# Expert units of tiles 2 and 3: one gather of joined u and v rows, batches of four, sums kept in PSUM

**Profiler page.** How to read it: one execution, slowest core, us unless ns; L and a number is a source line. 1 busy time by engine, 2 the same in 40 slices (tenths; PEclk the granted TensorE clock), 3 DMA queues, 4 the chain that set the end, 5 groups by cost and what they waited for, 6 DMA issues and landing times.

```text
span 1812.6 us, 17347 instructions
## 1 busy us (share of the span) xinstructions
PE 1392.1 (77%) x4200; PEld 726.4 (40%) x4200; DVE 1262.7 (70%) x3058; ACT 319.9 (18%) x956; POOL 1132.0 (62%) x1036
## 2 busy tenths in 40 slices
PE   7999956787778889899798575767676667686666
PEld 3466744444344545455444232323232323232222
DVE  1102329898678898988849777777777678777763
ACT  3002312131122223332202111111111111111002
POOL 0000016687777567677747777777777677777773
PEclk9999876898999899999899788988888888888888
DMA  7523029899999999999998999999999999999997
GB/s 263 176 72 149 1 78 395 299 375 381 409 409 409 370 335 382 392 351 370 400 399 314 374 376 376 382 369 401 388 403 395 344 364 410 389 397 368 353 388 263
DMA packets 171977, 610.41 MB, mean 337 GB/s; under 512 B 19767, under 2 KB 30135, under 8 KB 167268
## 3 DMA queue, kind: packets, MB, share of 16 engines
q0 software_dynamic: 147456, 536.94, 77.3%
q1 hardware_dynamic: 24420, 72.40, 10.9%
HBM read 606.61 MB, written 6.06 MB: 338 GB/s over the span
## 4 chain that ended last, share of the span: by engine, by line
DVE 31%; PE 29%; DMA 18%; issue 16%; POOL 4%; ACT 1%; DVEq 1%; POOLq 0%; SPq 0%; ACTq 0%
DMA arena<-in_peer_v,eidx 13%; PE bank L1120 10%; DVE arena L1464 10%; PE bank L876 6%; DVE arena L1470 5%; POOL arena L592 4%; DMA arena<-in_peer_u,eidx 3%; PE bank L979 3%; PE bank L874 2%; PE bank L1019 2%; DMA arena<-in_w_out 2%; PE bank L928 1%; DVE arena L1308 1%; DVE arena L1251 1%; PE bank L966 1%
## 5 line engine op out<-in xcount | busy, mean ns | idle before, releaser
L1120 PE MATMUL bank<-arena 128*128 128x512 f32 x1536 | 845.4, 694 | 325.2 <-DMA arena<-in_peer_v,eidx 211.1
L592 POOL DMA_INDIRECT arena<-in_peer_u,eidx x512 | 554.6, 1083 | 456.4 <-DVE eidx L1366 261.5
L1464 DVE CUSTOM_DVE_ANT_0 arena<-arena 128x1024 f32<-128x1024 f32 x512 | 620.1, 1226 | 171.1 <-DMA arena<-in_peer_u,eidx 151.5
L592 POOL DMA_INDIRECT arena<-in_peer_v,eidx x512 | 576.0, 1125 | 206.9 <-issue 139.4
L1120 PEld LDWEIGHTS bank<-arena 128*128 128x128 f32 x1536 | 315.5, 219 | 745.5 <-issue 627.1
L646 ACT ACTIVATE arena<-bank 128x512 f32<-128x512 f32 (+6 forms) x174 | 75.4, 441 | 762.8 <-PE bank L1031 221.8
L1470 DVE SCALAR_TENSOR_TENSOR arena<-arena,wgt 128x1024 f32<-128x1024 f32 x128 | 164.5, 1285 | 26.1 <-DMA arena<-in_peer_v,eidx 24.8
L1019 PEld LDWEIGHTS bank<-arena 128*128 128x128 f32 x768 | 130.4, 217 | 81.3 <-issue 60.4
L1019 PE MATMUL bank<-arena 128*128 128x128 f32 (+1 forms) x768 | 149.3, 341 | 14.7 <-DMA arena<-in_peer_sub_keys 13.2
L808 ACT ACTIVATE arena<-arena,wgt 128x128 f32<-128x128 f32 x384 | 115.7, 387 | 21.6 <-DVE wgt L1490 21.6
L876 PE MATMUL bank<-arena 128*128 128x512 f32 x256 | 110.4, 593 | 1.1 <-ACT arena L668 1.1
(11 more groups left out here) (138 smaller groups left out, 926.8 us busy)
## 6 DMA issues: line engine op xcount, KB each, us to landing
arena<-in_peer_w_q SPq DMA_DIRECT2D x24, 1024.0 KB, 8.1
arena<-in_w_in SPq DMA_DIRECT2D x10, 1024.0 KB, 5.1
arena<-in_w_out SPq DMA_DIRECT2D x2, 4096.0 KB, 22.2
arena<-in_peer_u,eidx POOLq DMA_INDIRECT x512, 7.1
arena<-in_peer_v,eidx POOLq DMA_INDIRECT x512, 7.0
arena<-in_w_out SPq DMA_DIRECT2D x8, 512.0 KB, 9.1
bias_copies<-bias_rows SPq DMA_DIRECT2D x1, 3840.0 KB
arena<-in_peer_sub_keys SPq DMA_DIRECT2D x24, 128.0 KB, 9.7
```

Source lines behind the costliest of these rows:

```text
L592: g.indirect_dma_start(ring[:, j % RING, :], None, table, bass.IndirectOffsetOnAxis(eidx[:, slot, j:j + 1], 0)).then_inc(sems[j % RING], 16)
L1120: ins = mm(ps[c][:, :], diag[:, pe_rows(j), :], v_ring[:, j % RING, c * 512:(c + 1) * 512], start=j == 0, stop=j == TOPK - 2)
L1464: v.tensor_tensor_reduce(r, r, hx_of(t), 1.0, 0.0, ALU.mult, ALU.add, hdot[:, slot % 2, j:j + 1]).then_inc(s_dot, 1)
```

**Starting point.**

| | us |
|---|---|
| device time, median of 3 runs | 1824.53 (1821.33 to 1826.34) |
| device time of the profiled execution | 1814.38 |
| its span | 1812.6 |
| PE busy | 1392.1 (77%) |
| DVE busy | 1262.7 (70%) |
| POOL busy | 1132.0 (62%) |
| ACT busy | 319.9 (18%) |
| bytes moved by DMA | 610.41 MB, mean 337 GB/s |
| of these by POOL's queue (the gathers) | 536.94 MB in 147456 packets |

**Computes.**

```python
x = x + jnp.concatenate([o_diff, o_nsa], axis=-1) @ w_out[l]
x = x + peer_ffn(rms_norm(x, norm_ffn_g[l]), ...)
return rms_norm(x, final_norm_g)

def peer_ffn(x, w_q, sub_keys, u, v):
    ...
    q = (xc @ w_q).reshape(PEER_CHUNK, PEER_HEADS, 2, PEER_DKEY // 2)
    s = jnp.einsum('chpk,hpnk->chpn', q, sub_keys).astype(f32)
    sv, si = lax.top_k(s, PEER_TOPK)
    ...                                   # e: 16 experts of each token and head
    gate = jax.nn.softmax(cv, axis=-1)
    h = jax.nn.gelu(jnp.einsum('cd,chkd->chk', xc, u[e]).astype(f32))
    return jnp.einsum('chk,chkd->cd', (gate * h).astype(xc.dtype), v[e])
```

**Change tried.** The host lays `u` and `v` side by side as `peer_uv`, so that one row of 8 KB holds both rows of an expert. Units 0 to 15 stay as they are. From unit 16 on (GU = 16), a unit issues 16 gathers of double rows into sixteen slots of 8 KB. After each four dots DVE computes the arguments of four weights, ACT makes four weights and three diagonals, PE adds three `v` halves and DVE adds the fourth to x two dots later. The PE sums stay in two PSUM banks for each tile until its last unit, and are added to x once. A slot is free for the next unit when its `v` half has been used. Unit 16 also fetches the last `v` rows of unit 15 by the old way.

```diff
--- before.py
+++ after.py
...
@@ -59,6 +59,9 @@
 RING = 8
 VD = TOPK // 4
 VP = TOPK - VD
+BATCH = 4
+ENTRY_ROWS = ((0,), (1,), (2,), (4,), (5,), (6,), (8,), (9, 10))
+ROWS_AT = (36, 44, 52, 60, 68, 84, 92, 100, 108, 116, 124, 164, 132, 140, 148, 156)
 GELU_C, GELU_S = 0.044715, 0.7978845608028654
 
 
...
         v_ring = at(132, RING, D)
-        hx = [at(164, 1, D), at(168, 1, D), at(68, GT, D)]
+        hx = [at(164, D), at(168, D), at(76, D), at(80, D)]
         hxT = [at(172, KD, P), at(172, KD, P), at(172, KD, GT * P)]
         qT = at(180, 2, GT * P)
         diag = at(182, VP, P)
+        rows_uv = [at(k, 2 * D) for k in ROWS_AT]
+        diag_uv = at(17, 2 * (BATCH - 1), P)
         s_sb = at(190, 2, P)
         s_cut = at(191, P)
         cand = at(191.5, 256)
         cand_cut = at(192.5, 256)
         onehot = at(191.5, 512)
         picked = at(193.5, 512)
-        g_fin = at(76, D)
+        g_fin = at(20, D)
 
         w2v = sb("w2v", [P, 2, HD])
         hid = sb("hid", [P, 4, 2 * N_CMP])
...
+        cube = sb("cube", [P, BATCH])
+        arg = sb("arg", [P, 2, BATCH])
+        gated = sb("gated", [P, 2, BATCH])
+        th_uv = sb("th_uv", [P, 2, BATCH])
+        wgt_uv = sb("wgt_uv", [P, 2, BATCH])
...
@@ -437,6 +450,12 @@
 
         def dense_steps(g):
             return attention_steps(g) + POST[g]
+
+        def sum_banks(t):
+            return ps[4:6] if t == NT - 1 else ps[6:8]
+
+        def batches(n):
...
                         v_gather(n - 1, (slot - 1) % 4, j, not second or j >= RING)
 
+            def row_free(n, j):
+
+                if isinstance(n, int) and n == GU:
+                    if j == 0:
+                        g.wait_ge(s_hx, NT)
+                        turn()
+                    elif 7 <= j < 12:
+                        g.wait_ge(s_dot, TOPK * (GU - 1) + min(10 + 2 * (j - 7), TOPK))
+                        turn()
+                    elif j >= 12:
+                        last = RING + 2 * (j - 12) + 1
+                        if on_dve(last):
+                            g.wait_ge(s_vdv, VD * (n - 1) + (last // 4 + 1))
+                            turn()
+                            last -= 1
+                        g.wait_ge(s_vmm, VP * (n - 1) + (pe_rows(last) + 1))
+                        turn()
+                elif on_dve(j):
+                    g.wait_ge(s_vdv, VD * n + (j // BATCH + 1 - VD))
+                    turn()
+                else:
+                    g.wait_ge(s_vmm, VP * n + (pe_rows(j) + 1 - VP))
+                    turn()
+
+            def row_gather(n, slot, j):
+
+                g.indirect_dma_start(rows_uv[j], None, uv_d,
+                                     bass.IndirectOffsetOnAxis(eidx[:, slot, j:j + 1], 0)).then_inc(s_row[j], 16)
+
+            def unit_uv(n, slot):
+
+                g.wait_ge(s_prep, n + 1)
+                turn()
+                for j in range(TOPK):
+                    if isinstance(n, int) and n == GU and j < RING:
+                        v_gather(n - 1, (slot - 1) % 4, 2 * j, True)
+                        v_gather(n - 1, (slot - 1) % 4, 2 * j + 1, True)
+                    row_free(n, j)
+                    row_gather(n, slot, j)
+
             for n in range(GU):
                 unit(n, n % 4)
-            with g.Fori(GU // 4, NU // 4) as quad:
+            for n in range(GU, GU + 4):
+                unit_uv(n, n % 4)
+            with g.Fori(GU // 4 + 1, NU // 4) as quad:
                 for s in range(4):
-                    unit(quad * 4 + s, s)
-            for j in range(TOPK):
-                v_gather(NU - 1, (NU - 1) % 4, j, True)
+                    unit_uv(quad * 4 + s, s)
 
         @block.scalar
         def _(act):
...
                         act.activation(diag[:, pe_rows(j), :], ident, ACT.Copy,
                                        scale=wgt[:, slot % 2, j:j + 1]).then_inc(s_dg, 1)
 
+            def weights_uv(n, b):
+
+                act.wait_ge(s_arg, 2 * batches(n) + (2 * b + 2))
+                act.activation(th_uv[:, b % 2, :], arg[:, b % 2, :], ACT.Tanh, scale=GELU_S).then_inc(s_th_uv, 1)
+                act.wait_ge(s_th_uv, batches(n) + (b + 1))
+                for r in range(BATCH):
+                    one = gated[:, b % 2, r:r + 1]
+                    ins = act.activation(wgt_uv[:, b % 2, r:r + 1], th_uv[:, b % 2, r:r + 1], ACT.Identity, scale=one,
+                                         bias=one)
+                ins.then_inc(s_w_uv, 1)
+                act.wait_ge(s_w_uv, batches(n) + (b + 1))
+                if not (isinstance(n, int) and n == GU and b < 2):
+                    act.wait_ge(s_vmm, n * VP + (BATCH - 1) * (b - 1))
+                for r in range(BATCH - 1):
+                    act.activation(diag_uv[:, (b % 2) * (BATCH - 1) + r, :], ident, ACT.Copy,
+                                   scale=wgt_uv[:, b % 2, r:r + 1]).then_inc(s_dg, 1)
+
             def unit(n, slot, k, w, dense, prep):
 
+                old = isinstance(n, int) and n < GU
...
@@ -1121,6 +1202,19 @@
                              start=j == 0, stop=j == TOPK - 2)
                 ins.then_inc(s_vmm, 1)
 
+            def v_sum_uv(n, slot, j):
+
+                t = GROUPS[NG - 1][slot % 2]
+                opens = isinstance(n, int) and n < GU + GT and j == 0
+                closes = isinstance(n, int) and n >= NU - GT and j == TOPK - 2
+                if opens:
+                    pe.wait_ge(s_hxT, 2 * NT)
+                pe.wait_ge(s_dg, n * VP + (pe_rows(j) + 1))
+                for c in range(2):
+                    ins = mm(sum_banks(t)[c][:, :], diag_uv[:, (j // BATCH % 2) * (BATCH - 1) + j % BATCH, :],
+                             rows_uv[j][:, D + c * 512:D + (c + 1) * 512], start=opens, stop=closes)
+                ins.then_inc(s_vmm, 1)
+
             def unit(n, slot, k, g, dense, prep):
                 start_head = prep and (g < NG - 1 or slot % 2 == 0)
                 if dense and n + 2 in FIRST_UNIT:
...
+                            v_sum(n - 1, (slot - 1) % 4, j)
+                        elif not (isinstance(n, int) and n in (0, GU)) and j < BATCH:
+                            v_sum_uv(n - 1, (slot - 1) % 4, TOPK - BATCH + j)
                     if prep and j == J_SCORES:
                         scores(n + 2, slot, k, P * len(GROUPS[g]))
                     if dense and (n, j) in places:
                         step(*places[(n, j)])
+                    if isinstance(n, int) and n == GU:
+                        if j < RING:
+                            for row in (2 * j, 2 * j + 1):
+                                if not on_dve(row):
+                                    v_sum(n - 1, (slot - 1) % 4, row)
+                        else:
+                            for row in ENTRY_ROWS[j - RING]:
+                                v_sum_uv(n, slot, row)
+                    elif not (isinstance(n, int) and n < GU) and not on_dve(j) and j >= BATCH:
+                        v_sum_uv(n, slot, j - BATCH)
 
             pe.wait_ge(s_hxT, 2)
             early_head(0)
             early_head(1)
-            for n in range(GU):
+            for n in range(GU + 4):
                 unit(n, n % 4, head_of(n + 2), GROUP_OF[tile_of(n + 2)], True, True)
-            with pe.Fori(GU // 4, NU // 4 - 1) as quad:
+            with pe.Fori(GU // 4 + 1, NU // 4 - 1) as quad:
...
@@ -1334,7 +1440,7 @@
 
             def best(n, slot):
 
-                if not (isinstance(n, int) and n < 4):
+                if isinstance(n, int) and 4 <= n < GU + 4:
 
                     dve.wait_ge(s_vmm, (n - 3) * VP)
                     dve.wait_ge(s_vdv, (n - 3) * VD)
...
@@ -1497,6 +1600,78 @@
                 v.tensor_tensor(x[:, t, 512:1024], x[:, t, 512:1024], ps[1][:, :], ALU.add).then_inc(s_acc, 1)
                 dve.wait_ge(s_acc, n + 1)
                 dve.wait_ge(s_accl, n + 1)
+
+            def dot_uv(n, slot, t, j):
+                dve.wait_ge(s_row[j], (n - (GU - 1)) * 16)
+                r = rows_uv[j][:, 0:D]
+                v.tensor_tensor_reduce(r, r, hx[t], 1.0, 0.0, ALU.mult, ALU.add,
+                                       hdot[:, slot % 2, j:j + 1]).then_inc(s_dot, 1)
+
+            def gates_uv(n, slot):
+
+                dve.wait_ge(s_eg, n + 1)
+                v.reciprocal(grec[:, :], gsum[:, slot:slot + 1]).then_inc(s_grec, 1)
+                dve.wait_ge(s_grec, n - (GU - 1))
+                v.tensor_scalar(gate[:, :], eg[:, slot, :], grec[:, :], 0.5, ALU.mult, ALU.mult).then_inc(s_gate, 1)
+
+            def weigh_uv(n, slot, b):
+
+                hd = hdot[:, slot % 2, BATCH * b:BATCH * b + BATCH]
+                dve.wait_ge(s_dot, n * TOPK + BATCH * (b + 1))
+                v.scalar_tensor_tensor(cube[:, :], hd, GELU_C, hd, ALU.mult, ALU.mult).then_inc(s_cube, 1)
+                dve.wait_ge(s_gate, n - (GU - 1))
+                v.tensor_tensor(gated[:, b % 2, :], hd, gate[:, BATCH * b:BATCH * b + BATCH],
```

(114 more changed lines are left out.)

**Estimate beforehand.** The prediction took row supply, partly POOL's issue pace, as the bound: 16 units from 45.1 to about 42 us save 50, about 5 come back, so 1824.5 - 45, near 1779; it took 1774 us, range 1738 to 1812.

**After the run.** Change in run time: -3.5%.

| | before | after |
|---|---|---|
| device time, median of 4 runs, us | 1823.16 (1821.33 to 1826.34) | 1759.88 (1757.43 to 1761.30) |
| ratio to before, 95% interval | | 0.9646 (0.9622 to 0.967) |
| span of the profiled execution, us | 1812.6 | 1759.5 |
| packets of POOL's queue | 147456 | 110592 |
| bytes moved, MB | 610.41 | 610.32 |

What follows compares the result with a forecast made beforehand.

Steps and rivals of the forecast that it cites:

- POOL has no room before: Kernel before, 1100 to 1700 us: 424 gathers, 465.9 us busy plus 135.6 us between them, fill 601.5 of 600 us.
- POOL leaves the path: Units from 16 on: halved gathers at about 1.42 us each need some 23 us of POOL a unit instead of 45.
- A unit falls from 45.1 to 42.1 us: Units from 16 on: bytes then decide, 17.2 MB a unit at 409 GB/s; 16 units save 50 us in all.
- the longer packets may give a little more rate: Gathers of 8 KB rows: a rate better than 409 GB/s could bring the time down to 1745 us.
- Back some 5 us for the longer last link and the changeover in unit 16: End of kernel (dot, weights, PE sum after the last row) and unit 16: about 5 us of the gain lost.
- DVE's own chain at most 39.1 us a unit: DVE, next limit after the bytes: 79.5 of 600 us waiting for rows leaves at most 520.5 us for its chain.
- The danger named: Batches of four: DVE stalls some 2 us in each, 39.1 us a unit become 47, about 1855 us; chance of slower 0.09.

**Why the prediction was right, and what its sum missed.**

The prediction was that the kernel goes from 1824.5 to 1774 us, with a range of 1738 to 1812, because POOL's 32 gathers a unit leave no room and the change halves them. It measured 1759.88 us against 1823.16: the gain was 63 us where 45 to 50 were forecast.

**The main cause.** Until the change, the expert units of tiles 2 and 3 ran at the pace at which POOL issued gathers, and now they run at the pace of the bytes. Before, between 1100 and 1700 us, 424 gathers kept POOL busy for 465.9 us, and the least gap of 0.304 us in front of each makes it 594.8 of 600; with the v rows cut to half their bytes the old kernel stayed at 1822.09 us (ratio 1.0011, 0.9983 to 1.0038). After, POOL waits 261.3 of 600 us for a free slot, the rate is flat at 421 GB/s, and with the double rows cut from 8 to 6 KB the new kernel falls from 1759.88 to 1658.43 us. With four small writes behind each gather, which slowed POOL to 3.50 us a double row, the new kernel took 1988.32 us, although its packets were the long ones. Not all of the gain is the halved number: with 32 gathers a unit kept, but the sixteen slots and batches of four in place, the kernel took 1791.9 us, so 30 us of the 62 between the old kernel (1822.13 us beside it) and the new one come with these, and 32 with the halved number and the longer packets.

**POOL has no room before: right, on a sum that does not show it.** The prediction added POOL's busy time and all its idle time to 601.5 of 600 us. Such a sum comes to the length of any stretch, 605.2 of 600 us in the new kernel too, where POOL has room. The 594.8 us with the least gaps show it, and the time that did not change with half of each v row left out bears it out.

**POOL leaves the path: right, a little less freely than forecast.** POOL was expected to need some 23 us a unit. One gather with its least gap costs 1.184 + 0.304 us, so 16 cost about 24 us of a unit of 41.0; the rest is waiting.

**A unit falls from 45.1 to 42.1 us: right in kind, too small.** It fell to 41.0 us. The 42.1 came from 17.2 MB at 409 GB/s, the rate of full queues with 4 KB rows; the 8 KB rows ran at 421. That the longer packets may give a little more rate was in the prediction, but outside its sum of 1779 us, and the 1774 taken left 5 us for it; over 16 units 1.1 us each are 18 us, and this is the term that was mis-sized. 45.1 to 41.0, both read between 1100 and 1700 us, is 66 us in 16 units; the profiles show 59.8 us between the first dot of unit 16 and the last row. The stretch from 1100 to 1700 us does not hold the end of the new kernel, where for 12 us the rate was 26 GB/s.

**Back some 5 us for the longer last link and the changeover in unit 16: right in size.** The end after the last row grew by 5.7 us (20.5 against 14.8) and unit 16 started 1.0 us later. The last row now still has to go through its dot, the weights on ACT, the PE sum and the final norm. What the prediction had not seen is the slow end of the supply before that last row.

**DVE's own chain at most 39.1 us a unit: safe but loose.** With the double rows cut to 6 KB, DVE waited for no row and did a unit in 36.0 us. The bound was taken as all time in which DVE did not wait for rows, 520.5 of 600 us, which also holds other idle time: DVE was busy for 465.5 of them. It did no harm here, since 41.0 lies above both; but a reader who took it for DVE's real need would have thought that only 2 us a unit were left, where 5 are.

**The danger named did not come.** It was that DVE stalls some 2 us for ACT or PE in each batch of four, for about 1855 us. The fourth row's add to x, which stands two dots behind the weighing and waits for ACT's weight, showed no idle time before it (0.0 us over 58 adds).

**What the prediction did not see: the slots and batches also sped POOL up.** With each slot filled by two 4 KB gathers, so 32 gathers a unit as before, the kernel took 1791.9 us, 30 us under the old one. POOL was still full, at 1.366 us a gather instead of 1.427: the gaps fell from 164.3 us over 489 gathers to 147.9 over 485, the least gap of 0.304 us each, and gathers ran 1.061 us instead of 1.091, as fewer of them started under a long operation of DVE (156 of 485 took more than 0.97 us, instead of 184 of 489). The other 32 us of the 62 are the halved number of gathers with the longer packets. How those split between the number and the length can't be read from a run: no run here moves 4 KB rows at the lower number of gathers. At 409 instead of 421 GB/s a unit would take 42.1 instead of 41.0 us, which puts the length at 18 us of the 32, an estimate.

**What to carry to other kernels.**

Where an engine issues the transfers, add its busy time and the least gap in front of each issue over a stretch: if these fill it, its issuing is the limit, whatever the DMA engines' busy share says. All its idle time must not be added, as that fills any stretch. To tell a DMA limit from a starved queue, look at the rate over time and at the time from issue to landing: in these runs flat and long (417 to 423 GB/s, 26.5 us) went with a limit by bytes, wandering and short (285 to 413 GB/s, 6.6 us) with a limit elsewhere. Joining two tables that are always read with the same index halves the issues and lengthens the packets at once, but it ties the buffer of the second half to the whole chain of the first. Sixteen slots were enough here; fewer were not tried.

**What the runs showed of the hardware.**

**A full-looking DMA share at a rate well under the limit.** The busy share of the gathers' queue was 82.6% at a total of 290 GB/s (the old kernel with v rows cut to 2 KB) and 86.7% at 311 GB/s (the new kernel with four small writes behind each gather), and all queues together 99% at 382 GB/s before, where the same 4 KB packets reach 409. The gathers' queue with double rows, POOL held up from 1100 to 1600 us, then unhindered from 1100 to 1700 us (packets, MB, share of 16 engines):

```profile
q0 software_dynamic: 20657, 150.37, 86.7%
```

```profile
q0 software_dynamic: 33608, 244.73, 98.1%
```

By these a packet of the same mean size, 7.3 KB, is on record for 336 ns in the starved queue (86.7% of 16 x 500 us over 20657) and for 280 ns in the full one.

**The rate by packet length, queues full.** The highest level that holds over slices was 408 to 413 GB/s with 4 KB rows, 416 to 419 with 6 KB and 417 to 423 with 8 KB. At 409 and 421 GB/s over 16 engines a packet takes 160.2 and 311.3 ns, so about 9 ns of each would not depend on its length, an estimate that takes every packet as a whole row; it gives 417 GB/s for 6 KB, as seen. The Trainium skill, page "DMA: Bandwidth & Descriptors", section "Why small descriptors are slow (HBM only)", names a fixed overhead of each packet as one reason for slow small ones; these rates agree in kind, from 8 down to 4 KB rows.

**A gather that starts under a DVE operation with two SBUF inputs takes longer.** From the timeline of the kernel after (start us, us, engine; L1607 is the dot, L1467 a product of two SBUF operands in the picking of experts):

```profile
1328.53 0.93 POOL L681 DMA_INDIRECT arena<-in_peer_uv,eidx  x1 [3.21 <-PE bank L1214]
1328.54 1.24 DVE L1607 CUSTOM_DVE_ANT_0 arena<-arena 128x1024 f32<-128x1024 f32 x1
...
1330.91 1.21 DVE L1607 CUSTOM_DVE_ANT_0 arena<-arena 128x1024 f32<-128x1024 f32 x1
1331.11 1.83 POOL L681 DMA_INDIRECT arena<-in_peer_uv,eidx  x1 [1.65 <-PE bank L1214]
...
1333.05 1.22 DVE L1607 CUSTOM_DVE_ANT_0 arena<-arena 128x1024 f32<-128x1024 f32 x1
1333.24 1.85 POOL L681 DMA_INDIRECT arena<-in_peer_uv,eidx  x1 [0.31 <-issue]
```

```profile
1167.60 0.69 DVE L1467 TENSOR_TENSOR arena<-arena,top_i 128x512 f32<-128x512 f32 x1
1167.68 1.42 POOL L681 DMA_INDIRECT arena<-in_peer_uv,eidx  x1 [0.73 <-issue]
```

The gather that starts just ahead of the dot takes 0.93 us. The two that start 0.2 us behind one take 1.83 and 1.85 us, and both end 0.82 us after the dot (1332.94 against 1332.12, 1335.09 against 1334.27). The one that starts 0.08 us behind the shorter operation takes 1.42 and ends 0.81 us after it. Over 1100 to 1700 us of the kernel before, 157 of the 424 gathers took more than 0.97 us, 1.37 in the mean; every one of them started under a dot or an add to x and ended 0.8 us after it, and the other 267 took 0.94. That is 68 us of POOL's 600, in the engine that set the pace. The length of DVE's operation is not what counts: in the kernel after and in the one with POOL held up, all 12 gathers that started within a product or comparison of two SBUF operands of 0.69 us, with 0.15 us or more of it left, were lengthened, up to 1.42 us, and ended 0.8 us after it. None was lengthened that started under an operation of 0.3 to 0.7 us with one tensor in SBUF (the reduction, the searches for a maximum) or with the second input in PSUM (the add of the PSUM sum to x), from 1100 to 1600 us of any of the six traces. Close starts go either way: in the kernel before 13 gathers started 0.03 to 0.04 us ahead of such a product and took 0.94, and so did 23 that started up to 0.06 us behind a dot or an add, and there the dot took up to 1.29 us instead of 1.22. The Trainium skill, page "SBUF — State Buffer", section "SBUF: two separate sides", describes the shared port pair of VectorE and GpSimd as an exclusive lock that whichever starts first holds for its whole length, and counts among VectorE's operations those with two SBUF inputs, against a GpSimd operation that reads SBUF. The gather takes its row indices from SBUF, the dot, the add to x and the product each have two SBUF inputs, and the rows agree with a wait until DVE's operation ends. No run moved a DVE operation to test it.
